# Differential attention scores from 32 contraction rows, two maps in alternation

### Which function is being tuned?

```python
scale = DIFF_QK ** -0.5                              # DIFF_QK = 32
kchunk = jnp.arange(s) // CHUNK                      # CHUNK = 64
def block(args):                                     # 128 queries
    q1b, q2b, qchunk = args
    mask = kchunk[None, :] <= qchunk[:, None]
    s1 = jnp.einsum('bhqd,bhkd->bhqk', q1b, k1).astype(F32) * scale
    s2 = jnp.einsum('bhqd,bhkd->bhqk', q2b, k2).astype(F32) * scale
    p1 = jax.nn.softmax(jnp.where(mask, s1, -jnp.inf), axis=-1)
    p2 = jax.nn.softmax(jnp.where(mask, s2, -jnp.inf), axis=-1)
    return jnp.einsum('bhqk,bhkd->bhqd', (p1 - lam * p2).astype(v.dtype), v)
```

### Which lines change?

The queries of a group are copied once, into plane 0, all 128 rows. The score matmuls of a differential step read only the 32 rows of their map from query and key. The two maps of a step are issued alternately, 512 keys at a time, after one wait that covers both maps; then come the two mask additions, each with its map's signal. The zeroing of the planes stays as it was.

```diff
--- before.py
+++ after.py
@@ -839,6 +839,23 @@
                     mm = transposed_projection(dst, w, P if second else 0)
                 mm.then_inc(wide_full, 1)
 
+            def pair_scores(s):
+
+                group, _, _, parity, tile = STEPS[s]
+                q, k = Q[SLOT_OF[group]][:, 0, :], K[SLOT_OF[group]][:, 0, :]
+                n = P * (tile + 1)
+                pe.wait_ge(wide_read, item_of[("s", s, 1)] - 1)
+                for c in range(0, n, 512):
+                    w = min(512, n - c)
+                    for m in range(2):
+                        row = 64 * parity + 32 * m
+                        nc.tensor.matmul(wide[item_of[("s", s, m)] % 2][:, c:c + w],
+                                         q[row:row + 32, P * tile:P * tile + P], k[row:row + 32, c:c + w],
+                                         start=True, stop=c + w < n)
+                for m in range(2):
+                    nc.tensor.matmul(wide[item_of[("s", s, m)] % 2][:, n - P:n], ident_b[:, :], mask_chunk[:, :],
+                                     start=False, stop=True).then_inc(wide_full, 1)
+
             def scores(s):
                 group, kind, pair, parity, tile = STEPS[s]
                 keys = key_tiles(kind, tile)
@@ -846,13 +863,13 @@
                 pe.wait_ge(wide_read, GROUP_READY[group] + 1)
                 if kind == "fox":
                     pe.wait_ge(aug_ready, group - 2)
-                for m in range(2 if kind == "diff" else 1):
-                    item = item_of[("s", s, m)]
+                if kind == "diff":
+                    pair_scores(s)
+                else:
+                    item = item_of[("s", s, 0)]
                     pe.wait_ge(wide_read, item - 1)
                     dst = wide[item % 2]
-                    if kind == "diff":
-                        q, k = Q[slot][:, 2 * parity + m, :], K[slot][:, 0, :]
-                    elif kind == "swa":
+                    if kind == "swa":
                         q, k = Q[slot][:, 2 * pair + parity, :], K[slot][:, 0, :]
                     else:
                         q, k = Q[slot][:, parity, :], K[slot][:, parity, :]
@@ -1213,9 +1230,7 @@
                 elif kind == "q":
                     act.wait_ge(q_zeroed, Q_ZEROED[group])
                     if group < 2:
-                        for m in range(4):
-                            last = nc.scalar.mul(Q[slot][32 * m:32 * m + 32, m, :], src[32 * m:32 * m + 32, :],
-                                                 32 ** -0.5)
+                        last = nc.scalar.mul(Q[slot][:, 0, :], src, 32 ** -0.5)
                     else:
                         for p in range(2):
                             m = p if group > 2 else (n - 2) + 2 * p
```

### What did one profiled run look like?

The page is one execution under the profiler, slowest core; times in us unless marked ns, Lnnn a source line. Parts: engine busy times, 40 slices in busy tenths (PEclk is TensorE's granted clock), DMA queues, the critical chain, the costliest instruction groups (busy, mean ns, idle before and its releaser), DMA issues.

```text
span 2270.3 us, 25962 instructions
## 1 busy us (share of the span) xinstructions
PE 1978.2 (87%) x8153; PEld 1255.5 (55%) x8153; DVE 1222.7 (54%) x2424; ACT 795.1 (35%) x1301; POOL 376.9 (17%) x253
## 2 busy tenths in 40 slices
PE   6999999979989999989897888888888898888880
PEld 3465565744644588657543555655565555556550
DVE  5866334253532421142256676767766766677766
ACT  3114323242431021350211444544444444444442
POOL 7200001000003300000050122222121111212123
PEclk9999999999999999999997999999998988999995
DMA  5110000000240041210116999989999898989864
GB/s 197 65 37 19 11 27 1 1 1 1 94 149 37 37 134 34 98 75 1 56 74 224 289 316 327 281 265 323 320 286 306 262 309 251 322 249 293 274 187 166
DMA packets 225530, 363.01 MB, mean 160 GB/s; under 512 B 13644, under 2 KB 176576, under 8 KB 225472
## 3 DMA queue, kind: packets, MB, share of 16 engines
q1 hardware_dynamic: 202432, 278.33, 35.9%
q0 software_dynamic: 21888, 79.70, 13.8%
q10 hardware_dynamic: 1152, 4.19, 0.5%
HBM read 301.38 MB, written 60.82 MB: 160 GB/s over the span
## 4 chain that ended last, share of the span: by engine, by line
PE 59%; DMA 17%; DVE 10%; ACT 5%; issue 4%; SPq 3%; DVEq 0%; POOLq 0%; POOL 0%; ACTq 0%
DMA gu_w<-in_exp_wu 15%; PE psum L806 12%; PE psum L1161 9%; PE psum L960 5%; DVE gu_lo L1857 4%; PE psum L1007 4%; PE psum L862 4%; PE psum L1145 4%; PE psum L835 3%; PE psum L1058 3%; PE psum L894 3%; PE psum L996 3%; PE psum L779 2%; PE psum L1037 1%; DMA acc<-arena,idx_now 1%
## 5 line engine op out<-in xcount | busy, mean ns | idle before, releaser
L1857 DVE TENSOR_TENSOR gu_lo<-gu_w,gu_hi 128x1024 fp32r<-128x1024 f32 x300 | 353.8, 1221 | 113.3 <-ACT gu_hi L1435 112.8
L1161 PE MATMUL psum<-arena 128*128 128x512 f32 x592 | 322.9, 696 | 38.2 <-DVE arena L1889 38.2
L1435 ACT CAST gu_hi<-gu_w 128x1024 fp32r<-128x1024 f32 x300 | 292.1, 1047 | 148.6 <-DMA gu_w<-in_exp_wu 148.5
L806 PE MATMUL psum<-arena 128*128 128x512 f32 (+1 forms) x640 | 283.6, 604 | 9.3 <-issue 3.2
L1145 PE MATMUL psum<-gu_hi,xgT_hi 128*128 128x512 f32 x592 | 262.2, 443 | 4.7 <-DVE xgT_lo L1848 4.7
L1145 PE MATMUL psum<-gu_hi,xgT_lo 128*128 128x512 f32 x592 | 232.3, 392 | 0.0
L1145 PE MATMUL psum<-gu_lo,xgT_hi 128*128 128x512 f32 x592 | 231.9, 392 | 0.0
L1161 PEld LDWEIGHTS psum<-arena 128*128 128x128 f32 x592 | 124.7, 222 | 193.6 <-issue 136.0
L806 PEld LDWEIGHTS psum<-arena 128*128 128x128 f32 (+1 forms) x640 | 121.0, 191 | 164.0 <-issue 159.6
L1457 ACT COPY arena<-psum 128x1024 f32<-128x1024 f32 x74 | 75.1, 1015 | 375.8 <-PE psum L1161 367.9
L1538 DVE TENSOR_REDUCE negm<-psum 128x1 f32<-128x256 f32 (+7 forms) x128 | 84.2, 673 | 188.6 <-PE psum L866 188.4
(11 more groups left out here) (264 smaller groups left out, 2776.4 us busy)
## 6 DMA issues: line engine op xcount, KB each, us to landing
gu_w<-in_exp_wg SPq DMA_DIRECT2D x65, 1024.0 KB, 9.6
gu_w<-in_exp_wu SPq DMA_DIRECT2D x65, 1024.0 KB, 12.1
arena<-in_exp_wd SPq DMA_DIRECT2D x65, 1024.0 KB, 6.5
h_res<-arena SPq DMA_DIRECT2D x16, 512.0 KB, 2.6
arena<-h_res SPq DMA_DIRECT2D x16, 512.0 KB, 7.4
arena<-in_xkv SPq DMA_DIRECT2D x8, 1024.0 KB, 7.7
arena<-in_w_in SPq DMA_DIRECT2D x12, 512.0 KB, 6.1
arena<-in_x SPq DMA_DIRECT2D x8, 512.0 KB, 5.7
```

The lines of the kernel that those rows point to most:

```text
L806: mm = nc.tensor.matmul(dst[0:m, HALF * half:HALF * half + HALF], w[:, k, c0:c0 + m], hT[:, k, HALF * half:HALF * half + HALF], start=(k = ...
L1161: mm = nc.tensor.matmul(wide[1][:, HALF * c:HALF * c + HALF], hT_exp[:, b, k, :], wd_w[b][:, k, HALF * c:HALF * c + HALF], start=(k == 0), ...
L1435: nc.scalar.copy(gu_hi[b][:, 2 * q:2 * q + 2, :], gu_w[b][:, 2 * q:2 * q + 2, :]).then_inc(gu_rounded, 1)
L1857: nc.vector.tensor_tensor(gu_lo[b][:, 2 * q:2 * q + 2, :], gu_w[b][:, 2 * q:2 * q + 2, :], gu_hi[b][:, 2 * q:2 * q + 2, :].bitcast(F32), A ...
```

### How fast was the old version?

| | before |
|---|---|
| time, median of 3 runs | 2250.78 us (2245.94 to 2252.3) |
| profiled execution, its own time (first to last instruction) | 2270.3 us |
| mean granted TensorE clock of the profiled execution | 0.941 |
| busy, whole span: PE / DVE / ACT | 1978.2 / 1222.7 / 795.1 us |
| busy from 200 to 230 us: PE / DVE / ACT | 29.89 / 23.15 / 15.35 us |
| granted clock from 172 to 200 us, and from 200 to 371 us | 0.88, 1.00 |

### What was predicted before the run?

The prediction took the loop VectorE, ScalarE, VectorE to bound the widest steps. An added wait of 0.2 to 0.5 us in twenty steps, about 5 us, with the single query copy hidden, gave 2256 us, range 2243 to 2278 us.

### What happened to the run time?

The kernel now needs 1.1% more time.

The changed kernel takes 2278.07 us (2275.09 to 2281.61) against 2249.22 us (2245.94 to 2252.3): ratio 1.0111, 95% interval 1.0069 to 1.0153, so 15.5 to 34.4 us slower.

A forecast was written before the change was run, and what follows sets the result against it.

The forecast's parts named there:

- VectorE and ScalarE set the wide steps: Widest differential steps: the loop VectorE, ScalarE, VectorE sets the 5.8 us, so faster scores alone do not shorten it.
- only half of each map would overlap: Two 1024-key maps: second half of one beside first half of the other, eight pieces become five, 2.2 us instead of 3.5.
- a full overlap: Widest steps: scores of 1.75 us plus 0.5 are just hidden by the normalising; time stays near 2251 us.
- the added wait for the second exponential: Both maps start only after step s-1's second exponential: 0.2 to 0.5 us more in twenty steps with 512 keys or more.
- the sizing of the first steps: Start of the differential stage: nothing added in narrow steps, 0.2 to 0.5 us in each with 512 keys or more.
- The rival, two row groups that do not overlap: Widest steps: 1.8 us more than normalising hides, on average 0.8 us in 32 steps, 2276 us; no separate chance given.
- no measurable change: Whole kernel: time within 0.3% of before, chance 0.43, against 0.40 for slower and 0.17 for faster.

### Why was the prediction right in its range and wrong in its reason?

The main cause of the slowdown, as far as the traces place it, is TensorE's clock. With the scores on 32 rows it is granted 1.2 GHz for long stretches of the differential stage where the 128-row scores had 2.4 GHz: from 181 to 206 us the granted clock is 0.50 against 0.95, at nearly the same busy time (23.02 and 23.47 of 25 us). With it the six steps of 256 to 640 keys at the start of the stage (steps 3 to 8) take 26.38 us against 21.13; with added 128-row matmuls that bring the clock to 1.00 they take 21.21 us, and with the same added matmuls on 32 rows the clock stays at 0.50 and they take 29.07 us. Idle time does not explain it: with 32-row scores in the old order TensorE was busy 54.00 of 54 us at 0.50, and the kernel took 2314.93 us, 2.7% more than the kernel before; with 128-row scores behind the joint wait it was busy 44.43 of the same 54 us at 1.00. The clock is low for a while at the start of the stage with 128-row scores as well (0.56 from 176 to 183 us in the kernel before); what the 32 rows change is how long that lasts.

Point by point:

- That VectorE and ScalarE set the wide steps, so that faster scores do not shorten them, held. The two maps went from 1.88 and 1.94 us to 1.99 us together, and the seven widest steps of the first group (640 to 1024 keys) went from 36.83 to 37.56 us.
- That only half of each map would overlap was too low: the two row groups overlapped throughout. The Trainium skill, "TensorE: Matmul & The Clock Gate", section "The mechanism", says that matmuls on different row groups run beside each other; the 1.99 us here agree with that. For a full overlap the prediction gave 2251 us, so the 27 us beyond that come from what its sum left out.
- That the added wait for the second exponential would cost the wide steps 0.2 to 0.5 us each was too much for the widest seven: about 0.1 us. At the full clock it cost nothing (36.74 us for these seven, with added 128-row matmuls in every step), and with the wait split per map the whole stage gained 2.0 us.
- The step that failed is the sizing of the first steps: nothing for those under 512 keys, and 0.2 to 0.5 us for wider ones. It took the instruction durations of the kernel before as given for the changed one. At the low clock the 512 keys of two maps take 2.08 us, longer than 1024 keys at the full clock. The five periods of steps 1 to 5 (128 to 384 keys) lost 1.83 us together, and the three of 512, 512 and 640 keys lost 1.07, 0.85 and 1.44 us.
- Nor did the sum hold the projections between the steps. Two of them ran partly at the low clock and took 16.88 and 15.80 us against 13.99 and 13.97, 4.7 us together.
- The rival, two row groups that do not overlap, gave 2276 us, close to the measured 2278.07 us, by a mechanism that did not occur; that is luck. So is the range: the forecast was 2256 us with a range up to 2278 us, and the time came out at the range's edge, slower by 1.1% where no measurable change was the likeliest case.

The sum as the traces bear it out: of the 16.5 us by which the stage grew, 5.25 us are in steps 3 to 8, where the clock is shown to be the cause, and 8.8 us in the four periods with projections, 4.7 of them in two projections that ran partly at the low clock. The fourteen widest steps hold 1.7 us and the others 0.7. Of all this the joint wait is worth about 2 us. The remaining 4.0 us in the periods with projections were not taken apart. Rows and order each lengthen these periods, from 72.23 us: to 79.92 us with 128-row scores in the changed kernel's order (one wait for both maps, alternation, both signals at the end), to 79.29 us with 32-row scores in the old order, and to 80.99 us with both. So the clock is not shown to be the whole cause there. The timed difference, 15.5 to 34.4 us, contains the stage's growth, but what of it beyond 16.5 us is real was not settled.

### What carries over to other kernels?

Before small contractions are packed into row groups, look at what else TensorE does in that stage: here the packing took the two score maps from 3.82 to 1.99 us where the clock was high, and the clock went to half in other parts of the stage, so the first steps and the projections paid. Read the granted clock by stretch, beside the busy share, before and after such a change; zero-padded 128-row matmuls that look wasteful may be what brings the high clock back. Where two maps get one signal, look at what the first could have started alone. And ask first whether TensorE ends the wait: in the wide steps VectorE and ScalarE did, so nothing was to be won there.

### What did the runs show of the hardware?

- A TensorE that is busy throughout can stay at its low clock: 54.00 of 54 us busy at 0.50 with 32-row scores, against 53.59 of 54 us at 1.00 with zero-padded 128-row scores in the same order. Zeros in the padded rows did not take the clock away. With 128-row scores the low clock at the start of the stage ended by 183.5 us (kernel before) and 194 us (alternating maps behind one wait); with 32-row scores it lasted to 210 us (alternating, the changed kernel) and 266 us (in the order of the kernel before).
- Added work changes the clock by its rows: the same eighteen matmuls of 256 columns, added to the first steps, gave 1.00 on 128 rows and 0.50 on 32 rows from 181 to 206 us.
- Two 32-row score maps, issued alternately, run fully beside each other, 1.99 us for eight instructions of 512 columns at the full clock.
